# Hybrid causal decoder trunk on 8 cores: mixer A's second pair of projections ahead of mixer B's fourth triple

**Trace summary.** The page is one execution under the profiler, slowest core; times in us unless marked ns, Lnnn a source line. Parts: engine busy times, 40 slices in busy tenths (PEclk is TensorE's granted clock), DMA queues, the critical chain, the costliest instruction groups (busy, mean ns, idle before and its releaser), DMA issues.

```text
span 687.9 us, 14478 instructions; the slowest of 8 cores (683.3 to 687.9 us)
## 1 busy us (share of the span) xinstructions
PE 649.0 (94%) x3987; PEld 318.7 (46%) x4062; DVE 466.3 (68%) x868; ACT 335.3 (49%) x588; POOL 49.9 (7%) x97
## 2 busy tenths in 40 slices
PE   1989999999999999999999999899999999999992
PEld 0434444444444444444455555446544555455440
DVE  4784557965578774587575548995568768745676
ACT  2723326564663334758623235565575432244673
POOL 0110010100000101101000011000001001000000
PEclk9999999999999999999999999999999999999997
DMA  8999999936282559956759689994507357371006
GB/s 190 201 200 209 221 166 218 161 62 91 36 118 33 75 79 192 157 143 96 236 135 252 138 124 179 262 102 82 94 15 113 73 107 128 65 124 32 1 32 248
DMA packets 45371, 89.25 MB, mean 130 GB/s; under 512 B 6240, under 2 KB 29280, under 8 KB 43872
## 3 DMA queue, kind: packets, MB, share of 16 engines
q0 software_dynamic: 13392, 45.85, 42.9%
q1 hardware_dynamic: 29312, 29.15, 17.1%
q10 hardware_dynamic: 2592, 13.33, 5.7%
HBM read 103.37 MB, written 16.06 MB: 174 GB/s over the span
## 4 chain that ended last, share of the span: by engine, by line
PE 79%; DMA 8%; DVE 6%; issue 4%; SPq 1%; ACT 1%; DVEq 1%; ACTq 0%
PE bank L599 26%; PE bank L721 17%; PE bank L730 16%; PE bank L746 6%; PE bank L736 4%; DMA h<-xp 3%; PE bank L607 3%; PE bank L663 2%; PE bank L709 2%; DMA Z<-glu 2%; DMA np_s<-wide_s 2%; PE bank L769 1%; PE bank L756 1%; DMA wide_s<-stp 1%; DVE dt L1168 1%
## 5 line engine op out<-in xcount | busy, mean ns | idle before, releaser
L599 PE MATMUL bank<-rows,wring 128*128 128x512 bf16 (+1 forms) x1191 | 233.7, 348 | 3.7 <-DVE glu L1016 1.3
L599 PEld LDWEIGHTS bank<-rows,wring 128*128 128x128 bf16 x1224 | 109.0, 98 | 118.1 <-issue 7.6
L730 PE MATMUL bank<-rows,wring 128*128 128x512 bf16 (+1 forms) x630 | 129.3, 346 | 0.6
L721 PE MATMUL bank<-rows,wring 128*128 128x512 bf16 (+1 forms) x626 | 120.0, 346 | 0.7
L730 PEld LDWEIGHTS bank<-rows,wring 128*128 128x128 bf16 x640 | 58.3, 98 | 62.8
L721 PEld LDWEIGHTS bank<-rows,wring 128*128 128x128 bf16 x640 | 56.6, 98 | 57.2 <-issue 0.9
L1120 DVE TENSOR_TENSOR h<-bank,h 128x512 f32<-128x512 f32 (+1 forms) x80 | 48.3, 610 | 47.0 <-PE bank L721 44.8
L800 ACT ACTIVATE stat<-h 128x512 bf16<-128x512 f32 (+1 forms) x104 | 56.1, 552 | 49.0 <-DVE h L1132 37.6
L1238 POOL DMA_DIRECT2D wring<-wts x74 | 39.6, 537 | 508.3 <-PE bank L599 188.2
L887 ACT ACTIVATE rows<-h 128x512 bf16<-128x512 f32 (+1 forms) x80 | 44.0, 563 | 48.4 <-DVE h L1120 46.5
L1126 DVE SCALAR_TENSOR_TENSOR at<-at,bank 128x512 f32<-128x512 f32 (+1 forms) x80 | 48.4, 605 | 27.8 <-ACT at L892 24.5
(11 more groups left out here) (110 smaller groups left out, 618.8 us busy)
## 6 DMA issues: line engine op xcount, KB each, us to landing
wring<-wts POOLq DMA_DIRECT2D x74, 512.0 KB, 8.3
Z<-glu SPq DMA_DIRECT2D x128, 67.0 KB, 5.7
h<-xp SPq DMA_DIRECT2D x8, 512.0 KB, 8.6
spared<-wring ACTq DMA_DIRECT2D x8, 512.0 KB, 8.5
wide<-xp ACTq DMA_DIRECT2D x2, 2048.0 KB, 11.6
wring<-spared POOLq DMA_DIRECT2D x8, 512.0 KB, 5.6
y_p<-h ACTq DMA_DIRECT2D x4, 1024.0 KB, 8.8
h<-xp SPq DMA_DIRECT2D x2, 2048.0 KB, 18.3
```

What stands on the lines that cost most here:

```text
L599: mm = pe.matmul(b[:, 0:T(t)], lhsT=wt(t, chunk, k), rhs=src[:, k, 0:T(t)], start=(k == 0), stop=(k == 7))
L721: mm = pe.matmul(b[:, 0:T(t)], lhsT=wt(t, chunk, k), rhs=yc(t)[:, k, 0:T(t)], start=(k == 0), stop=(k == 7))
L730: mm = pe.matmul(b[:, 0:T(t)], lhsT=wt(t, (f"gate{l}", oc), k), rhs=hb(t)[:, k, 0:T(t)], start=(k == 0), stop=(k == 7))
```

**Timings so far.**

- time, median of 3 executions: 693.01 us (lowest 692.03)
- the profiled execution's own time: 689.43 us
- its span on the slowest core: 687.9 us (cores 683.3 to 687.9)
- PE busy: 649.0 us, 94% of the span
- VectorE (DVE) busy: 466.3 us, 68%
- ScalarE (ACT) busy: 335.3 us, 49%
- GpSimd (POOL) busy: 49.9 us, 7%
- chain that ended last: PE 79%, DMA 8%, DVE 6%, issue 4%
- weights and data moved by DMA: 89.25 MB, mean 130 GB/s

**Computes.**

```python
hn = rmsnorm(h, norm_g[0])
a_bg, a_cg, a_x, a_z, b_val, b_gate, b_z = split(hn @ w_in_even)   # 7 x 512 columns
conv_a = causal_dwconv(buf_a, a_cg * a_x, conv_a_w)                # width 3
y_a = a_bg * conv_a * silu(a_z)
glu = b_val * sigmoid(b_gate)
conv_b = causal_dwconv(buf_b, glu, conv_b_w) + conv_b_bias         # width 31
y_b = silu(layernorm(conv_b)) * silu(b_z)
h = h + concat(y_a, y_b) @ w_out_even
h = h + (p[0] @ ple_proj[0]) * sigmoid(h @ ple_gate[0])
# layer 1: RMSNorm, projection, multi-scale causal pooling, gate, output projection,
# the same embedding step; at the end a final RMSNorm
```

**Change tried.** In the order of projections, the pair cg1, ax1 moves ahead of g3, v3, z3, for all units; the pieces of weights are cut anew to match. In the first dictionary of followers (units 0 and 1), `lnsum` follows az2 instead of cg3. In the second (units 2 and 3), convolution 3 follows bg1 instead of ax2. Convolution 2 is tied to ax1 in both dictionaries, before and after, and so moves ahead with it. The third dictionary (unit S) is as it was, and its convolution 1 stays tied to g3.

```diff
 PIECES = ([[("g", 0), ("v", 0)], [("g", 1), ("v", 1)], [("z", 0), ("z", 1)], [("cg", 0), ("ax", 0)],
-           [("g", 2), ("v", 2)], [("z", 2), ("bg", 0)], [("az", 0), ("g", 3)], [("v", 3), ("z", 3)],
-           [("cg", 1), ("ax", 1)], [("bg", 1), ("az", 1)], [("cg", 2), ("ax", 2)], [("bg", 2), ("az", 2)],
+           [("g", 2), ("v", 2)], [("z", 2), ("bg", 0)], [("az", 0), ("cg", 1)], [("ax", 1), ("g", 3)],
+           [("v", 3), ("z", 3)], [("bg", 1), ("az", 1)], [("cg", 2), ("ax", 2)], [("bg", 2), ("az", 2)],
            [("cg", 3), ("ax", 3)], [("az", 3), ("bg", 3)]]
...
-PROJECTIONS = [..., ("bg", 0), ("az", 0), ("g", 3), ("v", 3), ("z", 3), ("cg", 1), ("ax", 1), ("bg", 1), ("az", 1), ...]
+PROJECTIONS = [..., ("bg", 0), ("az", 0), ("cg", 1), ("ax", 1), ("g", 3), ("v", 3), ("z", 3), ("bg", 1), ("az", 1), ...]
 FOLLOWERS = [collections.defaultdict(list, d) for d in (
-    {("v", 2): [("conv", 0)], ("az", 0): [("conv", 1)], ("ax", 1): [("conv", 2)], ("ax", 2): [("conv", 3)], ("cg", 3): [("lnsum",)]},
-    {("ax", 0): [("conv", 0)], ("v", 2): [("conv", 1)], ("ax", 1): [("conv", 2)], ("ax", 2): [("conv", 3)], ("az", 2): [("lnsum",)]},
+    {("v", 2): [("conv", 0)], ("az", 0): [("conv", 1)], ("ax", 1): [("conv", 2)], ("ax", 2): [("conv", 3)], ("az", 2): [("lnsum",)]},
+    {("ax", 0): [("conv", 0)], ("v", 2): [("conv", 1)], ("ax", 1): [("conv", 2)], ("bg", 1): [("conv", 3)], ("az", 2): [("lnsum",)]},
     {("z", 2): [("conv", 0)], ("g", 3): [("conv", 1)], ("bg", 1): [("conv", 2)], ("bg", 2): [("conv", 3)], ("az", 2): [("lnsum",)]})]
```

More of the change, by code:

```diff
@@ L266, in total @@
     p.put("PE", p.now + WHOLE[t, n], "whole", t, n)
-PROJECTIONS = [("g", 0), ("v", 0), ("g", 1), ("v", 1), ("z", 0), ("z", 1), ("cg", 0), ("ax", 0), ("g", 2), ("v", 2), ("z", 2), ("bg", 0), ("az", 0), ("g", 3), ("v", 3), ("z", 3), ("cg", 1), ("ax", 1), ("bg", 1), ("az", 1), ("cg", 2), ("ax", 2), ("bg", 2), ("az", 2), ("cg", 3), ("ax", 3), ("az", 3), ("bg", 3)]
+PROJECTIONS = [("g", 0), ("v", 0), ("g", 1), ("v", 1), ("z", 0), ("z", 1), ("cg", 0), ("ax", 0), ("g", 2), ("v", 2), ("z", 2), ("bg", 0), ("az", 0), ("cg", 1), ("ax", 1), ("g", 3), ("v", 3), ("z", 3), ("bg", 1), ("az", 1), ("cg", 2), ("ax", 2), ("bg", 2), ("az", 2), ("cg", 3), ("ax", 3), ("az", 3), ("bg", 3)]
 FOLLOWERS = [collections.defaultdict(list, d) for d in (
[2 rows of a table removed]
[2 rows of a table added]
     {("z", 2): [("conv", 0)], ("g", 3): [("conv", 1)], ("bg", 1): [("conv", 2)], ("bg", 2): [("conv", 3)], ("az", 2): [("lnsum",)]})]
```

**Predicted.** The prediction took the matrix engine, busy 94% of the span, as the bound. Its terms, -1.5 + 1.8 + 1, gave +1.3 us at most, left at no change from 693.0 us: forecast 693.0 us, range 689.5 to 697.0.

**Outcome.** Slower: a run takes 4.1% more time than it did.

| | before | after |
|---|---|---|
| time, median | 692.52 us (4 executions) | 720.61 us (4 executions) |
| ratio | 1 | 1.0413, 95% interval 1.0373 to 1.0453 |
| span of the slowest core | 687.9 us | 715.8 us |
| spans of the cores | 683.3 to 687.9 us | 701.2 to 715.8 us |
| PE busy | 649.0 us | 655.6 us |

The kernel became 4.1% slower. In the experiments the kernel before was measured again beside them, at 689.63 us and, for the last, 688.30 us.

A forecast was written before the change was run, and what follows sets the result against it.

The forecast's parts named there:

- an order can give back only a few microseconds of waits: Whole kernel: gains limited to parts of 3.35 + 0.74 us and PE's VectorE waits, 1.3 and 1.9 us; well under 1%.
- the two waits on VectorE: PE's waits for "glu", 1.3 us, and the sample unit's sums, 1.9 us; about half of 3.2 us back, 1.5 us.
- unit 1's LayerNorm sums, called one chunk sooner: Unit 1's sum follows az2, 8 matmuls sooner; its 0.59 us wait grows by 1.8 us unless VectorE's chain is shortened.
- the term for the last convolutions of units 2 and 3: Convolution 3 of units 2 and 3, tight behind a 5.7 us transfer: 0.5 us lost on each, 1 us in all.
- three chunks: Claimed distance of convolution 3 behind v3 in units 2 and 3 after the change, where it was seven or more.
- The rival named in the prediction: Units 2, 3: both last convolutions wait 5.7 us each, plus unit 1's 1.8 us: about 706 us; over 2% slower: 2%.
- the sum: The forecast's total of gains and losses: -1.5 + 1.8 + 1 = +1.3 us at most, left at no change.

The follow-up runs named there:

- the last experiment: Changed kernel with convolution 2 of units 0, 1 behind z3, convolution 3 of units 2, 3 behind ax2, sums of units 0, 1 behind cg3: 690.28 us, ratio 1.0024.

**Why the prediction was wrong.**

The main cause of the 4.1%: convolutions of mixer B were called before the rows that they read had landed. PE waited for such rows 0.5 us before the change and 25.3 us after it, on the slowest core; the others waited 13.8 to 21.7 us, with spans of 701.2 to 711.7 us. Behind each long wait it ran for a few microseconds at the lower of its two clocks, 1.2 GHz instead of 2.4: the granted clock was 0.50 from 74 to 76 us, 0.89 from 380 to 440 us and 0.92 from 70 to 131 us where it had been 1.00, and the busy time rose by 6.6 us for the same work. Idle time up by 21.3 us and busy time by 6.6 us are the whole 27.9 us of the longer span. In the new order of projections, with convolution 2 of units 0 and 1 called behind z3 and convolution 3 of units 2 and 3 back behind ax2, so that the rows had time to land, the ratio fell from 1.0413 to 1.0044.

- That PE bounds the kernel, and that an order can give back only a few microseconds of waits: right.
- That 1.5 us of the two waits on VectorE come back, because VectorE is freer: the number came close by luck. On the slowest core the two fell from 3.2 to 2.0 us. The wait for the gated product hardly moved over the cores (0.5 to 1.3 us before, 0.5 to 1.2 after). The wait for the sample unit's sums fell on all cores, from 1.85 us to between 0.5 and 1.3, but PE had been held up for 13.8 us or more ahead of them. With the followers alone changed, in the old order of projections, PE was not held up and that wait rose to 2.88 us; with the last convolutions of units 2 and 3 back in their place it was 1.85 us again. So the earlier convolutions by themselves gained nothing there.
- That unit 1's LayerNorm sums, called one chunk sooner, would wait 1.8 us longer: right. On four cores of the changed kernel they waited 2.2 us, where it had been 0.59, so 1.6 us longer. The slowest core hides it, because the convolution ahead of them was late there and the matmuls between ran slowly. With only the followers changed, in the old order of projections, they waited 2.97 us, 2.4 us longer.
- The step that failed is the term for the last convolutions of units 2 and 3: "behind a transfer of 5.7 us that is tight, and I put 0.5 us on each, 1 us in all". It measured 16.6 us of waits (7.17, 3.64 and 5.83), and 13.8 to 17.5 us on every core. With this edit alone undone the ratio fell from 1.0413 to 1.0145. The 5.7 us were the median of one transfer. A convolution needs eight, issued one after the other by one engine, and the last must land: 14.1 us from the gated product to the last landing at 436 to 450 us, 18.9 us at 107 to 126 us, where the DMA engines were full. From the product to the call it had been 30.7 us in unit 2 and 29.4 us in unit 3, and the changed kernel left 8.6 and 8.4 us. The "three chunks" behind v3 are two of the unit's own (z3 and bg1), with some of the other units' between them.
- The rival named in the prediction, both last convolutions waiting out a whole transfer, had the right kind of wait with the wrong ceiling, 5.7 us each, and in unit 2 the wrong convolution. It missed that rows are issued in PE's order, so a late product at the head of SyncE's queue also holds the rows of other units, whose products were long ready. Unit 2's own last convolution did not wait; the two behind it did, 10.81 us. With only SyncE's order changed, so that the late rows were issued last, those two waits were gone, unit 2's own convolution waited 1.94 us, and the ratio was 1.0254. Its share of the time can't be told more exactly, since the clock moves with the waits. The Trainium skill, "DMA: Bandwidth & Descriptors", section "Issuing engines are not separate DMA queues", says that DMAs issued by different engines run on the same DMA engines and that issuing from several at once saves only the time it takes to initiate them. No run here issued rows from a second engine.
- Left out of the sum: convolution 2 of units 0 and 1 is tied to ax1 and moved with it, and so was called about 11 us sooner in unit 0, directly behind another convolution. That left 18.9 us behind its product, and its rows took 24.4 us. It waited 5.68 us on the slowest core, and unit 1's last convolution, whose v3 now came later, 3.04 us; on the other cores the two came to between 0 and 4.4 us. With convolution 2 behind z3 and convolution 3 of units 2 and 3 back behind ax2, both waits were gone on the slowest core (on one other core unit 1's last convolution waited 2.5 us) and the ratio was 1.0044.
- Left out as well: what a wait costs after it has ended. The sum had no term for the clock, and the measured one is 6.6 us, a quarter of the loss.
- That the new order of projections by itself changes little: right. With every follower given its room it cost 1.0024 (1.0012 to 1.0036). What this remainder consists of stays open; on the slowest core waits of 2.05 us for unit 1's rows and 1.92 us for unit 2's are in it.

**What to carry to other kernels.**

Before moving a consumer ahead, measure the whole path behind its producer in the trace, from the end of the producing instruction over every issue in the queue to the last landing, and compare it with the matmuls that stand between. Take it in the stretch where the consumer will stand: here it was 10.5 to 24.4 us by stretch, where the median of one transfer was 5.7 us. Ask too what else the move reorders: where one engine issues transfers in the consumers' order, a late one at the head delays all that follow. And count each new wait of the matrix engine of several microseconds dearer than its length, since the clock comes back late: 25.3 us of waits came with 6.6 us of busy time here.

**What the runs showed of the hardware.**

Behind the five waits of 3.04 to 7.17 us on the slowest core TensorE ran at a lower clock: 32 convolution matmuls of 128x256 took 1.77 to 1.90 us instead of 1.06, and those of 128x64 behind the fifth 0.62 instead of 0.52, with a granted clock of 0.50 behind three of the waits (74, 418 and 450 us) and 0.57 behind the one of 3.04 us. It was back after a few microseconds of work (the next 23 projection matmuls at 76 us took 6.08 us against 5.13). The added busy time came to 6.6 us over the five waits. The fall can come a little after the wait: on another core, behind 3.16 us, the convolution at 119.57 us still took 1.06 us, and the clock was 0.83 from 119.5 to 121 us and 0.50 from 121 to 123. Its length alone does not say what a wait costs: behind one of 2.54 us on a third core the clock stayed at 1.00 (48.5 to 54 us), while in the last experiment, behind one of 2.05 us, it was 0.56 from 117.4 to 119.2 us and the 32 matmuls took 1.75 us.

The issue of a transfer costs SyncE some 0.6 us, but in the stretch of 28 to 66 us, where the share of the DMA engines is near 1, single issues took up to 4.6 us. There the queue of issues is itself late: the gated product of unit 0's convolution 2 was done at 49.5 us, its eight transfers were issued from 54.5 to 64.2 us, behind those of another convolution, and the last landed at 74.0.
